# Expert stage of a decoder layer: 96 units of 128 gathered rows with three weight buffers and scatter-add output, in place of 36 fixed-capacity units and a combine pass

## The diff under test

Rows now have 2048 places per expert, are packed with their token number, gates and expert numbers (XW columns), and are scattered tile by tile inside the routing loop. The down bias of all four experts of a token is applied in the routing phase by one small matmul, and the residual with it goes straight to the output. After the loop a table of 96 units of 128 rows is made from the counts (as many as any split of 8192 rows over 32 experts can need); spare units read padding rows. Unit t uses buffer t % 3, and the three buffers walk through three consecutive thirds of the table. Weights, bias and rows are fetched by indirect DMA; where a unit has the same expert as the one before it in its buffer, its weight indices lie out of bounds and nothing is copied. Rows are now the stationary operand and weights stream. Each unit's result is scaled by gate and g2 and scatter-added into the output by GpSimd's queue. The zeroing of the scratch tensor in an earlier phase and the combine phase are gone. The diff below is cut; most removed lines stand in the listing above.

```diff
-CAP = 512
-NH = 4
-CH = 256
-NTOT = NE * CAP + NH * CH
+NU = 96
+XW = D + 32
+XROWS = NE * T
 EPS = 1e-6
 NEG = -30000.0
...
-                for i in range(NTOT // 256):
-                    e.dma_start(out=xg2[i], in_=zt).then_inc(*zero_out.tick("all"))
-                e.wait_ge(*zero_out.at("all"))
 
...
+                    n = t - 3
+                    if 0 <= n < NT:
+                        e.wait_ge(*V.at("asum", n))
+                        if n >= 1:
+                            e.wait_ge(*V.at("rk4", n - 1))
+                        e.matmul(pb[5][:, 0:NE], lhsT=triu_bf, rhs=a_one[:, n, :], start=True, stop=False)
+                        e.matmul(pb[5][:, 0:NE], lhsT=ones_bf, rhs=a_sum[:, n, :], start=False, stop=True).then_inc(*P.tick("rank", n))
...
+                    n = t - 4
+                    if 0 <= n < NT:
+                        e.wait_ge(*V.at("gT", n))
+                        for nb in range(2):
+                            if nb == 0:
+                                if n >= 1:
+                                    e.wait_ge(*V.at("corr", n - 1, 1))
+                            else:
+                                e.wait_ge(*V.at("corr", n, 0))
+                            e.matmul(pbtF[1], lhsT=gT[n % 2], rhs=bdn[:, nb * 512:(nb + 1) * 512], start=True, stop=True).then_inc(*P.tick("bd", n, nb))
+                e.wait_ge(*V.at("asum", NT - 1))
+                e.wait_ge(*V.at("lg", NT - 1))
+                e.matmul(pb[4][:, 0:NE], lhsT=ones_bf, rhs=a_sum[:, NT, :], start=True, stop=True).then_inc(*P.tick("cnt"))
...
+                    n = t - 1
+                    if 0 <= n < NT:
+                        b = n % 2
+                        e.wait_ge(*P.at("h2Tb", n))
+                        if n >= 2:
+                            e.wait_ge(*P.at("lg", n - 2))
+                        e.tensor_copy(out=h2T[b][:, 4:8, :], in_=pb[3][:, :].rearrange("p (a b) -> p a b", a=4)).then_inc(*V.tick("h2T", n))
+                    n = t - 4
+                    if 0 <= n < NT:
+                        for nb in range(2):
+                            e.wait_ge(*P.at("bd", n, nb))
+                            if nb == 0 and n >= 2:
+                                e.wait_ge(*G.at("x1b", n - 2))
+                            e.tensor_tensor(out=corr[n % 2][:, nb * 512:(nb + 1) * 512], in0=pbtF[1], in1=g2b[:, nb * 512:(nb + 1) * 512],
+                                            op=ALU.mult).then_inc(*V.tick("corr", n, nb))
+                    n = t - 3
+                    if 0 <= n < NT:
+                        e.wait_ge(*P.at("rank", n))
+                        if n >= 1:
+                            e.wait_ge(*V.at("s14", n - 1))
+                        e.tensor_tensor(out=rk4, in0=eq4[n % 3], in1=pb[5][:, 0:NE].unsqueeze(1).to_broadcast([128, 4, NE]),
+                                        op=ALU.mult).then_inc(*V.tick("rk4", n))
+                        e.wait_ge(*P.at("gT", n))
+                        if n >= 2:
+                            e.wait_ge(*P.at("bd", n - 2, 1))
+                        e.tensor_copy(out=gT[n % 2], in_=pbtF[0][0:NE, 0:128]).then_inc(*V.tick("gT", n))
+                        e.wait_ge(*V.at("rk4", n))
+                        e.tensor_reduce(out=s14, in_=rk4, axis=AX.X, op=ALU.add).then_inc(*V.tick("s14", n))
+                        e.wait_ge(*V.at("s14", n))
+                        e.scalar_tensor_tensor(out=d4, in0=idxf[n % 3], scalar=float(T), in1=s14, op0=ALU.mult, op1=ALU.add).then_inc(*V.tick("d4", n))
+                        e.wait_ge(*V.at("d4", n))
+                        e.tensor_scalar(out=dest_sb[:, n, :], in0=d4, scalar1=-1.0, scalar2=None, op0=ALU.add).then_inc(*V.tick("dest", n))
...
+                e.scalar_tensor_tensor(out=vals[:, 0:1], in0=eu, scalar=float(T), in1=t0, op0=ALU.mult, op1=ALU.add)
+                e.tensor_tensor(out=vals[:, 1:2], in0=cu, in1=t0, op=ALU.subtract)
+                e.scalar_tensor_tensor(out=vals[:, 2:3], in0=t1, scalar=8192.0, in1=eu, op0=ALU.mult, op1=ALU.add).then_inc(*V.tick("vals"))
...
+                e.tensor_scalar(out=xidx_sb[:, :], in0=xsel, scalar1=float(XROWS), scalar2=pcol[:, 1:2], op0=ALU.add, op1=ALU.add)
+                e.tensor_scalar(out=widx_sb[:, :], in0=pb[0][:, 2 * NU:3 * NU], scalar1=128.0, scalar2=pcol[:, 1:2], op0=ALU.mult, op1=ALU.add)
+                e.tensor_copy(out=bidx_sb[:, :], in_=pb[0][:, 2 * NU:3 * NU]).then_inc(*V.tick("idx0"))
...
+                e.wait_ge(*modb_in.at("modb"))
+                for t in range(NT + 5):
+                    n = t - 1
+                    if 0 <= n < NT:
+                        b = n % 2
+                        e.wait_ge(*V.at("h2a", n))
+                        e.tensor_tensor(out=h2f[b], in0=h2f[b], in1=sh2b, op=ALU.add).then_inc(*G.tick("h2", n))
+                    n = t - 3
+                    if 0 <= n < NT:
+                        e.wait_ge(*V.at("dest", n))
+                        e.wait_ge(*V.at("gates", n))
+                        e.wait_ge(*A.at("h2b", n))
+                        for k in range(4):
+                            e.indirect_dma_start(out=xg_d[:, :], out_offset=bass.IndirectOffsetOnAxis(ap=dest_sb[:, n, k:k + 1], axis=0),
+                                                 in_=h2r[n % 4].bitcast(I32), in_offset=None).then_inc(*rows_out[n % 4].tick(n))
+                    n = t - 4
+                    if 0 <= n < NT:
+                        e.wait_ge(*V.at("corr", n, 1))
+                        e.tensor_tensor(out=x1t[n % 6], in0=x1t[n % 6], in1=corr[n % 2], op=ALU.add).then_inc(*G.tick("x1b", n))
+                        e.wait_ge(*G.at("x1b", n))
+                        e.dma_start(out=out_d[n * 128:(n + 1) * 128, :], in_=x1t[n % 6]).then_inc(*x1_out[n % 6].tick(n))
...
+            wup_in = loaded("wup", 3); wdn_in = loaded("wdn", 3); bup_in = loaded("bup", 3)
+            xr_in = loaded("xr", 3); acc_out = count("acc_out", 16)
             AR.off = off_base
+            wup = [AR.get(BF16, [8 * 2 * D])]
             assert AR.off <= off_mix
...
+            wup += [AR.get(BF16, [8 * 2 * D]) for _ in range(2)]
+            wdn = [AR.get(BF16, [8 * D]) for _ in range(3)]
+            bup += [AR.get(F32, [2 * D]) for _ in range(2)]
+            xr = [AR.get(BF16, [XW]) for _ in range(3)]
+            xT = AR.get(BF16, [8, 128]); aT = AR.get(BF16, [8, 128]); ac = AR.get(BF16, [D])
+            gg = AR.get(F32, [D]); ll = AR.get(F32, [D]); yy = AR.get(F32, [D])
+            eqg = AR.get(F32, [4]); eqw = AR.get(F32, [4]); gate = [AR.get(F32, [1]) for _ in range(2)]
+            tok = [AR.get(I32, [1]) for _ in range(2)]
             AR.pop()
+            tails = [h[:, D:XW].bitcast(F32) for h in xr]
+            wup_f = w_up.rearrange("e (p r) n -> (e p) (r n)", r=8)
+            wdn_f = w_down.rearrange("e (p r) n -> (e p) (r n)", r=8)
+
+            def unit(t):
+                return (t % 3) * 32 + t // 3
+
+            def wu(t, k, n0):
+                return wup[t % 3][:, k * 2 * D + n0:k * 2 * D + n0 + 512]
+
+            def wd(t, k, n0):
+                return wdn[t % 3][:, k * D + n0:k * D + n0 + 512]
 
             def sp(e):
...
+                top_row = e.to_reg(NE * 128 - 1)
+                top_expert = e.to_reg(NE - 1)
+
+                def rows(t):
+                    e.indirect_dma_start(out=xr[t % 3].bitcast(I32), out_offset=None, in_=xg_d[:, :],
+                                         in_offset=bass.IndirectOffsetOnAxis(ap=xidx_sb[:, unit(t):unit(t) + 1], axis=0)).then_inc(*xr_in[t % 3].tick(t))
+
+                def up_weights(t):
+                    e.indirect_dma_start(out=wup[t % 3], out_offset=None, in_=wup_f[:, :], bounds_check=top_row, oob_is_err=False,
+                                         in_offset=bass.IndirectOffsetOnAxis(ap=widx_sb[:, unit(t):unit(t) + 1], axis=0)).then_inc(*wup_in[t % 3].tick(t))
+
+                def up_bias(t):
+                    e.indirect_dma_start(out=bup[t % 3], out_offset=None, in_=b_up[:, :], bounds_check=top_expert, oob_is_err=False,
+                                         in_offset=bass.IndirectOffsetOnAxis(ap=bidx_sb[:, unit(t):unit(t) + 1], axis=0)).then_inc(*bup_in[t % 3].tick(t))
+
+                def down_weights(t):
+                    e.indirect_dma_start(out=wdn[t % 3], out_offset=None, in_=wdn_f[:, :], bounds_check=top_row, oob_is_err=False,
+                                         in_offset=bass.IndirectOffsetOnAxis(ap=widx_sb[:, unit(t):unit(t) + 1], axis=0)).then_inc(*wdn_in[t % 3].tick(t))
+
+                rows(0)
+                up_weights(0)
+                up_bias(0)
+                rows(1)
+                up_weights(1)
+                up_bias(1)
+                down_weights(0)
+                up_weights(2)
+                up_bias(2)
+                down_weights(1)
+                down_weights(2)
+                for t in range(NU + 1):
+                    if t < NU and t + 2 < NU:
```

(155 more changed lines are left out.)

555 lines of the change are left out of this document (151 added, 404 removed).

## What the kernel has to compute

```python
def moe_ffn(h, w_router, b_router, w_up, b_up, w_down, b_down):
    logits = (xt @ w_router + b_router).astype(jnp.float32)
    top_val, top_idx = lax.top_k(logits, TOP_K)          # 4 of 32
    gates = jax.nn.softmax(top_val, axis=-1)
...
    def expert_block(args):
        xb, e = args
        hc = xb @ w_up[e] + b_up[e]                      # 1024 -> 2048
        g = jnp.minimum(hc[:, :D_FF], SWIGLU_LIMIT)      # limit 7.0
        lin = jnp.clip(hc[:, D_FF:], -SWIGLU_LIMIT, SWIGLU_LIMIT)
        act = (lin + 1.0) * g * jax.nn.sigmoid(SWIGLU_ALPHA * g)
        return act @ w_down[e] + b_down[e]               # 1024 -> 1024
...
    y_rows = y_rows * row_gate[:, None].astype(y_rows.dtype)
    y = jax.ops.segment_sum(y_rows, row_tok, num_segments=N + 1)[:N]
...
        x = x + g1 * mixed
        h2 = rms_norm(x, norm2_g[l]) * (1.0 + sc2) + sh2
        x = x + g2 * moe_ffn(h2, w_router[l], b_router[l], w_up[l], b_up[l], w_down[l], b_down[l])
```

## The kernel as it stood

| | |
|---|---|
| Time before, median of 2 runs | 6055.32 us (5990.72 to 6119.92) |
| Span of the profiled execution, slowest core | 5955.6 us |
| Spans of the 8 cores in it | 5871.1 to 5955.6 us |
| PE busy over the span | 4049.7 us (68%) |
| DVE busy | 2537.9 us (43%) |
| ACT busy | 1704.2 us (29%) |
| POOL busy | 598.5 us (10%) |
| DMA moved | 547.86 MB, mean 92 GB/s |
| of it by GpSimd's queue (q0) | 319.87 MB, 31.1% of 16 engines |

### Profiler output for the unedited kernel

One profiled execution on the slowest core, in us unless ns is written; L12 is line 12 of the kernel. 1 busy time (PEld: TensorE's weight loads), 2 busy tenths in 40 slices (PEclk: granted clock), 3 DMA queues, 4 the chain that ended last, 5 costly groups with the idle time before them and its releaser, 6 DMA issues.

```text
span 5955.6 us, 60031 instructions; the slowest of 8 cores (5871.1 to 5955.6 us)
## 1 busy us (share of the span) xinstructions
PE 4049.7 (68%) x18232; PEld 1760.6 (30%) x18232; DVE 2537.9 (43%) x4640; ACT 1704.2 (29%) x3059; POOL 598.5 (10%) x645
## 2 busy tenths in 40 slices
PE   6443333373779787797787974429989989989860
PEld 5311111131233222332323232314444444444430
DVE  1354344315232322323313033446666666666547
ACT  2464454422334343343433312111111111111110
POOL 0032232200000000000000000040000000000224
PEclk9766666686779777796867687659999999999985
DMA  5750000010000000000000022179999999999978
GB/s 172 218 185 0 7 8 0 0 29 9 6 6 1 6 1 6 6 1 6 6 0 1 1 53 73 51 189 193 193 194 197 194 193 195 199 195 199 198 185 303
DMA packets 244725, 547.86 MB, mean 92 GB/s; under 512 B 42368, under 2 KB 55104, under 8 KB 244032
## 3 DMA queue, kind: packets, MB, share of 16 engines
q0 software_dynamic: 169296, 319.87, 31.1%
q1 hardware_dynamic: 51728, 142.37, 7.5%
q10 hardware_dynamic: 23392, 81.80, 4.3%
HBM read 648.85 MB, written 143.13 MB: 133 GB/s over the span
## 4 chain that ended last, share of the span: by engine, by line
PE 54%; DVE 16%; issue 9%; ACT 8%; DMA 7%; POOL 4%; DVEq 1%; another core or an unknown queue 0%; ACTq 0%; POOLq 0%; SPq 0%; PEldq 0%
PE pb L1390 8%; PE pb L1394 8%; PE pb L883 5%; PE pb L834 4%; PE pb L1413 4%; PE pb L831 4%; PE pb L885 3%; PE pbt L1413 3%; PE pb L805 2%; PE pb L615 2%; PE pb L619 2%; DVE arena L525 1%; PE pb L1076 1%; POOL arena L572 1%; POOL arena L574 1%
## 5 line engine op out<-in xcount | busy, mean ns | idle before, releaser
L939 ACT ACTIVATE arena<-pb 128x512 bf16<-128x512 f32 (+1 forms) x832 | 473.0, 572 | 698.9 <-PE pb L834 512.2
L1390 PE MATMUL pb<-arena 128*128 128x512 bf16 (+1 forms) x2304 | 531.0, 375 | 101.3 <-DMA arena<-w_up 57.0
L1444 ACT ACTIVATE arena<-arena 128x512 f32<-128x512 f32 (+1 forms) x288 | 174.5, 606 | 1411.9 <-DVE arena L1473 1411.9
L1000 DVE RECIPROCAL arena<-pb 128x512 f32<-128x512 f32 x32 | 107.5, 3358 | 1014.1 <-PE pb L885 1014.1
L1394 PE MATMUL pb<-arena 128*128 128x512 bf16 (+1 forms) x2304 | 523.6, 371 | 0.0
L883 PE MATMUL pb<-arena 128*128 128x512 bf16 (+1 forms) x832 | 358.1, 430 | 42.7 <-ACT arena L939 39.6
L831 PE MATMUL pb<-arena 128*128 128x512 bf16 (+1 forms) x832 | 365.6, 439 | 30.5 <-ACT arena L939 21.7
L392 PE MATMUL pb<-arena 128*128 128x512 bf16 x384 | 162.7, 601 | 327.1 <-DVE arena L483 270.7
L885 PE MATMUL pb<-arena 128*128 128x512 bf16 (+1 forms) x832 | 360.6, 433 | 0.0
L1390 PEld LDWEIGHTS pb<-arena 128*128 128x128 bf16 x2304 | 226.8, 99 | 361.4 <-issue 123.3
L834 PE MATMUL pb<-arena 16*128 16x512 bf16 x704 | 313.3, 445 | 0.0
(11 more groups left out here) (254 smaller groups left out, 5968.9 us busy)
## 6 DMA issues: line engine op xcount, KB each, us to landing
arena<-w_up POOLq DMA_DIRECT2D x64, 2048.0 KB, 60.7
arena<-w_down POOLq DMA_DIRECT2D x32, 2048.0 KB, 74.7
yall_scr<-arena SPq DMA_DIRECT2D x69, 512.0 KB, 9.2
xg_scr<-arena SPq DMA_DIRECT2D x68, 512.0 KB, 18.1
yall_scr<-arena ACTq DMA_DIRECT2D x68, 512.0 KB, 8.2
arena<-xg_scr SPq DMA_DIRECT2D x32, 1024.0 KB, 23.9
arena<-ada_w POOLq DMA_DIRECT2D x16, 1024.0 KB, 7.2
arena<-b_down ACTq DMA_DIRECT2D x32, 512.0 KB, 15.6
```

Source lines behind the costliest of these rows:

```text
L939: e.activation(out=pT[ci % 3][:, 0:nq], in_=pb[ci % 2][:, 0:nq], func=AF.Exp, scale=SCALE).then_inc(*A.tick("exp", n))
L1390: m = e.matmul(pb[bb * 2][:, 0:nn], lhsT=wup[wb][:, k, f * 128:(f + 1) * 128], rhs=xeT[:, k, 0:nn], start=(k == 0), stop=(k == 7))
```

## Measured

Change in run time: +11.9%.

The changed kernel took 6722.53 us (6687.19 to 6757.88, 2 runs) against 6055.32 us before. So compared, the change made the kernel 1.1189 times as long, 95% interval 1.1034 to 1.1344 (the ratio of the two medians above is 1.110). The prediction of 5810 us, faster, was wrong in its direction, and the time lies outside its range.

A forecast was written before the change was run, and what follows sets the result against it. PE's 1300 us, 500 for loads imperfectly hidden on GpSimd's queue and 40 for the first load make about 1850, saving 150; routing saves 50. Span about 5760, timed 5810 us, range 5500 to 6170.

The forecast's parts named there:

- just hides: Expert phase: 1.30 us of VectorE, an issue and a 7.90 us scatter-add fit within an undisturbed unit of about 13.5 us.
- The rival that it priced: Expert phase: every weight set stops compute via the scatter-add chain, 2200 us, time 6130; slower by over 2% given 0.28.
- the forecast's 1850: Expert phase from the end of routing: PE's 1300 us, 500 above it and 40 for the first load.
- The pace without waits: Expert phase: 48 matmuls make 10.4 us per unit, about 13.5 with transposes and the eviction wait; 96 units 1300 us.
- The allowance for loads: Expert phase: 500 us above PE's 1300 for neighbouring weight sets running at DMA speed, and 40 for the first load.
- queued behind: Expert phase, GpSimd's queue: scatter-adds and row gathers wait behind a new expert's weights, at 41 us per set.
- 50 us less: Routing: the separate placing, 115 us, moves into the loop with a longer chain per tile; 50 us counted as saved.

## Looking back

### Why the prediction was wrong

The changed kernel took 6722.5 us; the forecast was 5810, less than the 6055 of before.

**The main cause.** VectorE's first instruction of each unit, a 0.15 us copy of the token numbers into one of two buffers, waits for the scatter-add that was issued at the end of the unit just before. That puts the whole scatter-add in series with 14 us of other work, in 94 of 96 units. With four token buffers and nothing else changed the kernel took 6052 us, 671 less (some 620 by the ratios to before, as the two were timed on different occasions). With only the first three weight sets loaded the kernel took 6085 us with two token buffers and 5435 with four, 650 less (a single run), so the wait costs about the same whether weights load or not. In the trace VectorE stood 1284.7 us at this copy. PE's clock is a part of it: in an undisturbed round of this chain the 16 down matmuls, which come after PE has waited, took 5.46 us at a granted clock of 0.65, between its levels of 1.2 GHz (0.50) and 2.4 GHz (1.00), and 3.61 us at 1.00 in the kernel without the wait and the later loads, 1.85 us less in a round of 21.13.

**The step that failed.** The prediction said that an undisturbed unit "just hides" the scatter-add, since 1.30 us of VectorE, an issue and 7.90 us are less than 13.5. It looked at one wait, that of the result's operation for the single result buffer, which alone leaves the transfer a whole unit. It overlooked the wait of the token copy on the same counter, which comes right behind that operation in VectorE's order. An undisturbed unit took 21.13 us, not 13.5. The rival that it priced had the right place, the scatter-add chain, but the wrong condition: it made the chain bite only beside loads. It gave 6130 us (its 2200 us in place of the forecast's 1850 make 6160), still far below 6722.

**The pace without waits was right.** 13.5 us per unit were forecast; with four token buffers and only the first three weight sets loaded a unit took 13.46 us, of which 10.51 are the 48 matmuls, forecast at 10.4.

**The allowance for loads was too small.** 500 us were allowed for imperfect overlap and 40 for the first load. The later sets, up to 31 on a core, cost 638 us in the changed kernel and 616 with four token buffers (each time against the same kernel without them), some 20 us each of the 41 that a set had kept the queue busy before. The first three sets are more than one load: the expert phase with four token buffers and no other loads took 1433 us on a core with a granted clock of 0.98, of which 96 units of 13.46 are 1292; the rest, 141 us, is put down to filling three buffers and draining.

**The reason given for the loads' cost was wrong for the result's transfer.** The prediction has scatter-adds and row gathers "queued behind" the weights. With the result written by SyncE's queue to a scratch tensor instead, writes beside a load still took 15 to 23 us against 2.66, and the later sets cost 812 us (6335 against a single run of 5523), more than the 638 with one queue. The order in the queue is therefore not what slows the result; sharing of the DMA engines or of memory is what remains, and no run parts these two. For the row gathers the question is open: they stood behind the weights in every run, and with four token buffers PE waited 468.7 us for them, in 30 waits, against 62.0 in the changed kernel. The Trainium skill, page DMA: Bandwidth & Descriptors, section Issuing engines are not separate DMA queues, says that transfers started by different engines end up on the same 16 DMA engines and interleave; the 15 to 23 us beside loads issued by another engine agree with it.

**Routing grew instead of shrinking.** 50 us less were forecast. The phase took 387 to 425 us on the eight cores before and 450 to 469 after, some 55 us more, with the separate placing loop gone. A tile went from about 17 to 27.6 us. The shift of the norm stands on GpSimd behind four row scatters and the residual add; in the kernel with four token buffers, moving that shift back to VectorE took a tile from 26.4 to some 22 us and the phase from 449 to 455 down to 380 to 397 us, 62 less. That removes the whole growth of the phase, but not the 50 us that were to come off.

**The sum.** Against the forecast the copy's wait is 671 us, the loads 116 more than allowed (616 against 500), filling and draining 101 more (141 against 40), routing some 105 more. That is 993 us where 912 were missed; the terms come from different cores and executions, and the 80 us between are not explained.

**What the change could have brought.** With four token buffers in place of two the kernel took 1.0151 times the time of before (1.0034 to 1.0267), so no gain was left to be had by that alone. The streamed matmul work fell by three tenths and the combine phase went, but before had PE and DMA full at once, and the weight sets fell only from 36 to between 32 and 34. The DMA share in the expert phase with four token buffers was 0.8 of 16 engines against 1.05. Its trace shows loads in bunches: three scatter-adds in a row took 27.4, 42.0 and 39.5 us beside them. That a longer lead than two units would cover a set was not tried.

### What to carry to other kernels

List every wait on a slow transfer's counter, also those of tiny instructions, and ask for each which instruction of the engine stood before it: a buffer of 512 bytes, kept twice and not four times, cost 10% of this kernel. When both PE and DMA are full, cutting the work of one brings little unless the other is cut too. An elementwise operation moved to GpSimd stands in order behind that engine's DMA issues (0.97 to 1.47 us for each row scatter here), so ask what it will wait behind and not only what it takes (2.35 us here).

### What the hardware showed that was not expected

- A scatter-add of 512 KB took 6 to 7 us with no weight load near it, and a plain write of the same bytes on SyncE's queue 2.66 to 3.83 us.
- Moving the write to another queue did not shield it from loads: it took 15 to 23 us beside them, with no weight in that queue.
- The clock was low where PE waited, and that lengthened the chain that made it wait. Over the expert phase the granted clock was 0.69 to 0.76 on the eight cores after, with PE busy 0.46 to 0.52 of the time; with four token buffers and only three weight sets it was 0.98, with PE busy 0.84 of the time (core 5). In one wait of the changed kernel it stood at 0.50, the level of 1.2 GHz, and over the 5.8 us of down matmuls that followed it was 0.60.
